# Three blocks taken together behind each join in a three-pass matmul kernel, in place of two and then one

**Profiler page.** How to read it: one execution, slowest core, us unless ns; L and a number is a source line. 1 busy time by engine, 2 the same in 40 slices (tenths; PEclk the granted TensorE clock), 3 DMA queues, 4 the chain that set the end, 5 groups by cost and what they waited for, 6 DMA issues and landing times.

```text
span 2896.1 us, 35684 instructions
## 1 busy us (share of the span) xinstructions
PE 2842.8 (98%) x12786; PEld 2294.5 (79%) x12786; DVE 1549.4 (54%) x2139; ACT 1031.2 (36%) x1377; POOL 125.1 (4%) x97
## 2 busy tenths in 40 slices
PE   8999999999999999999999999999999999999997
PEld 6877888788887877788878888788887777788886
DVE  5954555654434684455564443644435777654433
ACT  4334534432223333634343222423223345432221
POOL 0020000000000002000000000000000520000001
PEclk9999999999999999999999999999999999999999
DMA  4232233233332324133323333233332510133332
GB/s 137 73 101 78 84 98 105 73 109 94 100 93 70 95 70 119 56 101 97 107 83 94 94 97 100 80 101 94 96 93 84 156 52 1 58 111 99 94 99 70
DMA packets 80061, 261.97 MB, mean 90 GB/s; under 512 B 10032, under 2 KB 10416, under 8 KB 79184
## 3 DMA queue, kind: packets, MB, share of 16 engines
q1 hardware_dynamic: 74416, 252.24, 29.6%
q10 hardware_dynamic: 5536, 8.29, 1.1%
HBM read 247.38 MB, written 2.10 MB: 86 GB/s over the span
## 4 chain that ended last, share of the span: by engine, by line
PE 90%; DVE 7%; issue 2%; ACT 1%; DMA 0%; ACTq 0%; SPq 0%; DVEq 0%
PE bank L426 27%; PE bank L427 27%; PE bank L428 27%; PE bank L1122 2%; PE bank L1106 1%; PE bank L1099 1%; DVE w_lo L513 1%; DVE u_lo L544 1%; DVE lev_q L1452 1%; DVE ffn_out L584 1%; PE bank L1098 1%; PE bank L923 1%; PE bank L954 1%; DVE mix_out L584 1%; PE bank L962 0%
## 5 line engine op out<-in xcount | busy, mean ns | idle before, releaser
L426 PE MATMUL bank<-u_hi,w_hi 128*128 128x512 f32 x2472 | 982.4, 397 | 13.5 <-DVE w_lo L513 5.8
L428 PE MATMUL bank<-u_hi,w_lo 128*128 128x512 f32 x2472 | 964.2, 390 | 0.0
L427 PE MATMUL bank<-u_lo,w_hi 128*128 128x512 f32 x2472 | 964.2, 390 | 0.0
L513 DVE TENSOR_TENSOR w_lo<-raw,w_hi 128x1024 fp32r<-128x1024 f32 x490 | 612.1, 1250 | 657.2 <-ACT w_hi L509 645.5
L509 ACT ACTIVATE w_hi<-raw 128x1024 fp32r<-128x1024 f32 x490 | 514.8, 1051 | 404.0 <-PE bank L428 358.1
L426 PEld LDWEIGHTS bank<-u_hi,w_hi 128*128 128x128 f32 x2472 | 465.5, 188 | 134.8 <-DVE u_lo L544 21.2
L427 PEld LDWEIGHTS bank<-u_lo,w_hi 128*128 128x128 f32 x2472 | 465.5, 188 | 100.3 <-issue 6.0
L428 PEld LDWEIGHTS bank<-u_hi,w_lo 128*128 128x128 f32 x2472 | 465.1, 188 | 97.6
L427 PE MATMUL bank<-hid_lo,w_hi 128*128 128x512 f32 x704 | 273.9, 389 | 0.0
L426 PE MATMUL bank<-hid_hi,w_hi 128*128 128x512 f32 x704 | 273.9, 389 | 0.0
L428 PE MATMUL bank<-hid_hi,w_lo 128*128 128x512 f32 x704 | 273.9, 389 | 0.0
(11 more groups left out here) (238 smaller groups left out, 2756.7 us busy)
## 6 DMA issues: line engine op xcount, KB each, us to landing
raw<-in_weights SPq DMA_DIRECT2D x410, 512.0 KB, 3.5
raw<-in_weights SPq DMA_DIRECT2D x48, 256.0 KB, 2.7
raw<-in_weights SPq DMA_DIRECT2D x32, 384.0 KB, 3.1
rot_s<-rot_in ACTq DMA_DIRECT2D x32, 128.0 KB, 2.4
q_s<-q_in ACTq DMA_DIRECT2D x52, 64.0 KB, 2.6
x<-in_x SPq DMA_DIRECT2D x4, 512.0 KB, 6.4
ret_mask<-in_ret_mask SPq DMA_DIRECT2D x2, 1024.0 KB, 6.0
out<-x SPq DMA_DIRECT2D x8, 256.0 KB, 2.1
```

The costliest lines, as they stand in the source:

```text
L426: nc.tensor.matmul(out, st_hi, mv_hi, start=first, stop=False)
L427: nc.tensor.matmul(out, st_hi, mv_lo, start=False, stop=False)
L428: return nc.tensor.matmul(out, st_lo, mv_hi, start=False, stop=last)
L513: nc.vector.tensor_tensor(w_lo[:, bl.slot(p), :], raw[:, bl.raw(p), :], w_hi[:, bl.slot(p), :].bitcast(F32), ALU.subtract).then_inc(lo_spl ...
```

**Starting point.**

- time, median of three runs: 3007.65 us (2894.15 to 3008.66)
- the profiled execution's own time: 2897.89 us
- its span: 2896.1 us, granted TensorE clock 0.994
- TensorE matmuls: 2842.8 us busy, 98% of the span
- VectorE: 1549.4 us, 54%
- ScalarE: 1031.2 us, 36%
- chain that ended last: TensorE 90%, VectorE 7%, issue 2%, ScalarE 1%

**Reference program.**

```python
def rms_norm(x, w):
    y = x * lax.rsqrt(jnp.mean(x * x, axis=-1, keepdims=True) + EPS)
    return y * w

def first_block(x, ...):
    for layer in range(2):
        m = mixer_block(rms_norm(x, norm_mix_pre[layer]), ...)      # begins with h @ w_in
        x = x + rms_norm(m, norm_mix_post[layer])
        f = swiglu(rms_norm(x, norm_ffn_pre[layer]), w_gate, w_up, w_down)
        x = x + rms_norm(f, norm_ffn_post[layer])

def swiglu(h, w_gate, w_up, w_down):
    return (silu(h @ w_gate) * (h @ w_up)) @ w_down
```

**Change tried.** A function for three blocks takes the place of that for two: nine matmuls for each tile of u, into three banks. It waits for the low halves of three blocks and for three drained banks before its first matmul. The third block on its own goes away. All other engines' programs stay as they are.

```diff
-        def pe_pair(pe, bl, p, ou, e, in_hi, in_lo, in_ready, inst):
-            for i in range(2):
+        def pe_triple(pe, bl, p, ou, e, in_hi, in_lo, in_ready, inst):
+            for i in range(3):
                 pe.wait_ge(lo_split, bl.n(p + i) + (RAW + 1))
                 pe.wait_ge(drained[ou.bank(e + i)], ou.uses(e + i) + 1)
             for k in range(KD):
                 pe.wait_ge(in_ready.sem, in_ready.upto(inst, k + 1))
                 w = slice(k * P, (k + 1) * P)
-                for i in range(2):
+                for i in range(3):
...
         def pe_ffn(pe, s, f, bl, ou, pre, post, li=None):
-            pe_pair(pe, bl, 0, ou, 0, u_hi, u_lo, u_lo_ev, s)
-            pe_block(pe, bl, 2, ou, 2, u_hi, u_lo)
+            pe_triple(pe, bl, 0, ou, 0, u_hi, u_lo, u_lo_ev, s)
             pe_sums_pre(pe, pre, s, li)
...
-                pe_pair(pe, bl, 0, ou, 0, u_hi, u_lo, u_lo_ev, s)
-                project(2)
+                pe_triple(pe, bl, 0, ou, 0, u_hi, u_lo, u_lo_ev, s)
                 pe.wait_ge(consts_in, CONSTS)
                 pe_sums_pre(pe, "pre0", s, li)
...
-            pe_pair(pe, bl, 0, ou, 0, u_hi, u_lo, u_lo_ev, 5)
-            for i in range(2, 14):
+            pe_triple(pe, bl, 0, ou, 0, u_hi, u_lo, u_lo_ev, 5)
+            for i in range(3, 14):
+                if i == 3:
+                    pe_sums_pre(pe, "pre3", 5)
+                    pe_sums_tm(pe, "tm3")
...
-                if i == 2:
-                    pe_sums_pre(pe, "pre3", 5)
-                    pe_sums_tm(pe, "tm3")
```

**After the run.** The edit cost 3.8% of the run time.

| | before | after |
|---|---|---|
| median of ten timed executions | 3006.08 us (2893.54 to 3008.99) | 3005.69 us (3002.50 to 3007.49) |
| executions near 2895 us / near 3006 us | 4 / 6 | 0 / 10 |
| span of the profiled execution | 2896.1 us | 3005.3 us |
| granted TensorE clock, mean | 0.994 | 0.952 |

The changed kernel is always at the upper of the two levels of the kernel before. The ratio 1.038 (95% interval 1.0367 to 1.0394) sets it against the executions of the kernel before at the lower level; the medians differ by 0.4 us because the kernel before was at the upper level six times in ten. In a second measurement six timed executions of the changed kernel gave 3006.96 us in the median, none under 3004 us, and the ratio 1.0386 (1.0369 to 1.0402).

A forecast was written before the change was run, and what follows sets the result against it. TensorE was taken to bound the kernel, busy for 98% of the span. Terms of -7.5, -0.6 and +5.3 us summed to -2.8 us on 2894 us: 2891.5 us predicted, range 2884 to 3010 us.

The forecast's parts named there:

- TensorE bounds the kernel, and its gaps between tiles of u go: Last join: TensorE busy 98% of the span; three blocks take 16.35 us instead of 18.92, nearly all 2.57 us of gaps gone.
- VectorE's unchanged work keeps part of that, so some 1.5 us a join are gained: Inner joins: statistics wait some 0.4 us for VectorE, fourth block starts about 1.5 us earlier; five such joins give 7.5 us.
- 0.6 us gained at the second layer's entry: Second layer's entry, where VectorE copies parameters before the split: a smaller gain than at other joins, put at 0.6 us.
- The first join waits for a third block's low half and loses 5.3 us: Kernel's start: the triple waits for all three blocks, the third's low half ending at 22.1 us; about 5.3 us lost.
- The sum, -2.8 us: Whole kernel: -7.5 at five joins, -0.6 at the second layer's entry, +5.3 at the first join; -2.8 us of 2894 us.
- The lower level as the likeliest case: Whole kernel: times before lie at 2894 and 3008 us; the lower was taken as likeliest, the upper kept inside the range.
- The strongest way to the other side: Joins: VectorE's squares and split cut inner gains to 0.3 us each, late start stays whole; about 2898 us, no separate chance.

**Why the prediction was right on the joins and wrong on the time.**

The main cause of the measured outcome is the granted TensorE clock in the attention, whose instructions the change doesn't touch: 1.2 GHz for 249 us in the changed kernel, 2.4 GHz in the profiled execution of the kernel before. From the wait ahead of the attention to the end of its projection it costs 112.9 us, which is more than the whole difference of the spans, 109.2 us. With one idle gap of 0.87 us at the attention's entry filled by a matmul, and the joins left as changed, the kernel took 2895.24 us, with no execution above 2895.79 us. With the same filling the kernel before took 2895.90 us, and none of its four executions was above 2896.15 us; without it 18 of 36 were near 3006 us.

- **TensorE bounds the kernel, and its gaps between tiles of u go: right.** Two blocks together and then the third took 18.92 us in the last join; three together take 16.45 us, without gaps. 16.35 us were forecast.
- **VectorE's unchanged work keeps part of that, so some 1.5 us a join are gained: right in mechanism, too low in size.** The sum of squares waits 0.25 us for VectorE. The last join's fourth block starts 17.9 us behind the join's first matmul in place of 19.35 us, 1.4 us gained there; over whole parts the first three feed-forward parts became 6.5 us shorter together, the last one 1.7 us, the attention block's entry 2.0 us: 10.2 us where 7.5 us were forecast.
- **0.6 us gained at the second layer's entry: wrong sign.** VectorE's chain (squares, 2.36 us in which it sat idle, parameter copies, the split) ends TensorE's wait there; TensorE came 2.4 us earlier and waited 3.54 us in place of 1.10 us, so the join itself gained nothing. The second mixer became 0.7 us longer, and the clock accounts for it: behind the wait TensorE worked 4.9 us at 1.2 GHz in place of 3.4 us, and half of the difference is lost.
- **The first join waits for a third block's low half and loses 5.3 us: right.** TensorE starts at 22.25 us in place of 16.75 us; 5.8 us are lost up to the end of the first mixer.
- **The sum, -2.8 us: about right, outside the attention.** Up to the wait ahead of the attention the changed kernel is 2.0 us early, and the last feed-forward part gives 1.7 us more. With the clock held through the attention in both, the spans are 2892.7 and 2894.0 us, and the times can't be told apart.
- **The lower level as the likeliest case: the step that failed.** The prediction saw times before at 2894 and at 3008 us and kept the upper one inside its range, but gave the choice between them no term in the sum and no rival, as if the change couldn't move it. It didn't ask where in the kernel the 114 us are. The page before couldn't show it, since its execution was one of the lower level; but the kernel has one long stretch of short, gapped matmuls, and its entry has a wait. With the change the level was no longer open: the changed kernel was at the upper one in 16 of 16 executions, the kernel before in 18 of 36, and the difference, 112.9 us in the attention, is 40 times the forecast sum. The strongest way to the other side, as it was named (the inner gains eaten, 2898 us), was not the one that came.

How the change reaches the attention is shown in part only. The joins' new order doesn't force the fall: with 2.2 us of extra work far ahead of the attention the whole change took 2895 us in two of four executions. Nor is it needed: the kernel before fell in 18 of 36 executions without it. What the traces point to is the moment at which TensorE comes to the attention, counted from the clock's return. In the kernel before the clock falls for 6.8 us at a wait of 4.5 us ahead of the attention, in the changed one for 10.2 us; it returned 19.1 us ahead of the first score before, and 17.9 us after. In each of the four traces in which it fell again, that was 20.5 us behind its return, however old the scores were by then. This is a reading of six traces, and no run set that moment by itself. The Trainium skill (TensorE: Matmul & The Clock Gate, Part 1) says that the gate's window is free-running: "it doesn't reset when your kernel starts". This case agrees as far as it goes: one program, the kernel before, came out at either level on the same chip.

Not settled: why the changed kernel, unshifted, fell every time, while with 0.9 us of work added one execution of four was at 2895 us; which part of the change does it, since no run made it at the first join alone or at the others alone; and which of the two at the entry, the idle 0.87 us or the scores 0.4 us apart, weighs more. The filling matmul took the idle time away and left the scores as they were. No run changed the scores.

**What to carry to other kernels.**

Where times of one program lie at two levels, find out in which stretch the levels differ before a change of a few microseconds is costed: the level is then the largest term, and a change elsewhere can go with one level every time. Look for an entry where dense matmuls end, a short wait follows, and a long stretch of short matmuls begins; one matmul in the wait (a row of 1.02 us, with no delay of the first score) was worth 110 us here, in the changed kernel and in half of the executions of the one before. And where a wait ends by another engine's chain that hasn't moved, work moved ahead of it gives nothing: at the second layer's entry 2.4 us went straight into the wait.

**What the runs showed of the hardware.**

- The clock stayed at 1.2 GHz through 249 us in which TensorE's rows show it busy nearly all the time (248.7 us), and came back at 2573.3 us, behind the attention's last unit (the transposes that follow it start at 2570.0 us). Where it was still at 2.4 GHz some 4 us into the attention, it kept that to the end. Each of the eight traces shows one or the other.
- The fall needed no long idle time: 0.87 us, and scores at 0.4 us. The Trainium skill (TensorE: Matmul & The Clock Gate, HAM oscillation) tells of falls at waits for transfers that are several times as long; in this case the clock fell at a wait of 4.5 us for VectorE and again behind 0.87 us of idle time, and the second fall cost the more, 110 us against some 4 us (an estimate: half of the 8.0 us from the wait's end to the clock's return).
- More work made the kernel faster: 2.2 us of extra matmuls took two of four executions to 2895 us, where none of 16 was without them; why these two and not the others is open.
